# Output projection of a hybrid decoder block as seven block products, twelve of fourteen low parts made by VectorE

**Trace summary.** How to read it: one execution, slowest core, us unless ns; L and a number is a source line. 1 busy time by engine, 2 the same in 40 slices (tenths; PEclk the granted TensorE clock), 3 DMA queues, 4 the chain that set the end, 5 groups by cost and what they waited for, 6 DMA issues and landing times.

```text
span 430.0 us, 7479 instructions
## 1 busy us (share of the span) xinstructions
PE 412.2 (96%) x2768; PEld 339.7 (79%) x2768; DVE 264.7 (62%) x633; ACT 204.2 (47%) x402; POOL 202.8 (47%) x261
## 2 busy tenths in 40 slices
PE   5899999999999999899999999999999999999994
PEld 5788887888778877677787878788788878878994
DVE  2769998799989999998989711321331331331444
ACT  6744587823434667877756532212222222231533
POOL 0364352464269712227152465665665565565630
PEclk9999999999999999999999999999999999999998
DMA  8995992623931455101010127542333333233105
GB/s 286 147 257 163 152 277 71 189 78 98 291 62 40 99 93 156 50 1 24 28 51 2 49 58 273 159 112 88 96 99 96 99 98 99 98 98 99 49 3 194
DMA packets 71747, 48.19 MB, mean 112 GB/s; under 512 B 20368, under 2 KB 67104, under 8 KB 71712
## 3 DMA queue, kind: packets, MB, share of 16 engines
q1 hardware_dynamic: 71408, 47.39, 42.6%
q10 hardware_dynamic: 304, 0.33, 0.2%
HBM read 43.20 MB, written 4.19 MB: 110 GB/s over the span
## 4 chain that ended last, share of the span: by engine, by line
PE 66%; DVE 25%; issue 3%; ACT 3%; POOL 1%; DMA 1%; DVEq 0%; POOLq 0%; ACTq 0%
PE bank L1089 19%; PE bank L1091 18%; PE bank L1090 18%; DVE bank L1502 6%; DVE X L1502 5%; DVE prob L1841 3%; PE bank L1372 3%; PE bank L1393 3%; PE bank L1354 2%; DVE prob L1864 2%; DMA ident<-in_ident 1%; DVE X L1722 1%; DVE probT L1850 1%; PE bank L1385 1%; DVE flat_k L1676 1%
## 5 line engine op out<-in xcount | busy, mean ns | idle before, releaser
L736 POOL TENSOR_TENSOR w_lo<-raw,w_hi 128x256 fp32r<-128x256 f32 (+2 forms) x220 | 165.1, 782 | 141.7 <-ACT w_hi L787 130.6
L1089 PE MATMUL bank<-hT_lo,w_hi 128*128 128x512 f32 x288 | 114.9, 399 | 2.3 <-DVE hT_lo L1542 1.1
L1091 PE MATMUL bank<-hT_hi,w_hi 128*128 128x512 f32 x288 | 112.4, 390 | 0.0
L1090 PE MATMUL bank<-hT_hi,w_lo 128*128 128x512 f32 x288 | 112.2, 390 | 0.0
L787 ACT ACTIVATE w_hi<-raw 128x1024 fp32r<-128x1024 f32 (+2 forms) x56 | 58.5, 1044 | 65.8 <-PE bank L1091 65.0
L1089 PEld LDWEIGHTS bank<-hT_lo,w_hi 128*128 128x128 f32 x288 | 54.0, 188 | 16.0 <-issue 3.0
L1091 PEld LDWEIGHTS bank<-hT_hi,w_hi 128*128 128x128 f32 x288 | 54.1, 188 | 11.6
L1090 PEld LDWEIGHTS bank<-hT_hi,w_lo 128*128 128x128 f32 x288 | 54.1, 188 | 10.3
L999 ACT ACTIVATE prob<-prob,nmax 128x128 f32<-128x128 f32 (+2 forms) x64 | 35.1, 552 | 11.4 <-DVE nmax L1841 11.3
L1048 ACT ACTIVATE tmp<-bank 128x512 f32<-128x512 f32 x16 | 9.5, 597 | 60.0 <-PE bank L1091 57.6
L1913 DVE SCALAR_TENSOR_TENSOR tmp<-tmp,bank 128x512 f32<-128x512 f32 x8 | 5.5, 688 | 49.6 <-ACT tmp L1048 49.6
(11 more groups left out here) (253 smaller groups left out, 749.1 us busy)
## 6 DMA issues: line engine op xcount, KB each, us to landing
raw<-in_w_in SPq DMA_DIRECT2D x28, 512.0 KB, 3.8
raw<-in_w_in SPq DMA_DIRECT2D x16, 256.0 KB, 3.9
raw<-in_w_out SPq DMA_DIRECT2D x8, 512.0 KB, 3.7
x_sb<-in_x SPq DMA_DIRECT2D x4, 512.0 KB, 5.2
raw<-in_w_proj_s SPq DMA_DIRECT2D x4, 512.0 KB, 3.4
raw<-in_w_proj_nsa SPq DMA_DIRECT2D x8, 256.0 KB, 4.0
r_sb<-in_x SPq DMA_DIRECT2D x1, 2048.0 KB, 8.6
out<-r_sb SPq DMA_DIRECT2D x7, 256.0 KB, 2.3
```

The lines of the kernel that those rows point to most:

```text
L736: ins = nc.gpsimd.tensor_tensor(lo[:, ks, cs], whole[:, ks, cs], hi[:, ks, cs].bitcast(F32), ALU.subtract)
L1089: nc.tensor.matmul(dst, w[0], x[1], start=first, stop=False, skip_group_check=True)
L1090: nc.tensor.matmul(dst, w[1], x[0], start=False, stop=False, skip_group_check=True)
L1091: return nc.tensor.matmul(dst, w[0], x[0], start=False, stop=last, skip_group_check=True)
```

**Timings so far.**

| what | value |
|---|---|
| time, median of 3 | 431.74 us |
| the profiled execution's own time | 431.85 us |
| its span, first to last instruction | 430.0 us |
| mean granted TensorE clock | 0.996 |
| busy: PE (TensorE matmul) | 412.2 us (96%) |
| busy: DVE (VectorE) | 264.7 us (62%) |
| busy: ACT (ScalarE) | 204.2 us (47%) |
| busy: POOL (GpSimd) | 202.8 us (47%) |
| addition of a 128x512 bank to the residual, L1929 | 692 ns each |
| moved by DMA | 48.19 MB, mean 112 GB/s |

**Task.**

```python
    for l in range(DEPTH):                      # DEPTH = 1, T = 512 tokens, D_MODEL = 1024
        h = rmsnorm(x, norm_g[l])
        proj = h @ w_in[l]
...
        branch_a = (o_nsa * jax.nn.silu(gate_nsa)) @ w_proj_nsa[l]
...
        branch_b = (o_s5 * jax.nn.silu(gate_s5)) @ w_proj_s5[l]
        mg_a, mg_b = jnp.split(mg, N_BRANCHES, axis=-1)
        merged = jax.nn.sigmoid(mg_a) * branch_a + jax.nn.sigmoid(mg_b) * branch_b
        x = x + merged @ w_out[l]
    return rmsnorm(x, final_g)
```

**Change tried.**

```diff
-    b += [(f"wa{n}", 1) for n in range(4)]
-    b += [(f"wo{q}_{h}", 1) for q in (2, 3) for h in range(2)]
+    b += [(f"wo{n}_{h}", 0) for n in ("11", "21", "22") for h in range(2)]
...
+PRODUCTS = ("P1", "P7", "P2", "P6", "P4", "P5", "P3")
+PIECE_PLACE = ("oT", "w0", "w1", "h0", "h1", "h2", "h3", "oT", "w0", "w1", "h0", "h1", "h2", "h3")
+PIECE_BEHIND = ("A7", "MA6", "MA7", "MA7", "MA7", "MA7", "MA7", "P1_1", "P1_1", "P7_1", "P7_1", "P2_1", "P2_1", "P6_1")
+LOW_ON_VECTOR = tuple(range(2, 14))
+LOW_ON_GPSIMD = tuple(p for p in range(14) if p not in LOW_ON_VECTOR)
...
+    for n, reads_of in (("P1", (1, 1)), ("P7", (1, 1)), ("P2", (1, 1)), ("P5", (1, 2))):
+        for t in range(2):
+            pj(f"{n}_{t}", reads_of[t])
+    for n, base, reads_n in (("P6", "P1", 3), ("P4", "P7", 1)):
+        for t in range(2):
+            use(f"{n}_{t}", jobs[f"{base}_{t}"][0], reads_n)
+    use("P3_0", jobs["P5_0"][0])
+    for n, base in (("P3_1a", "P2_0"), ("P3_1b", "P2_1")):
+        use(n, jobs[base][0])
...  (loads)
+                if name in ("mgb2", "pa1", "mga3", "mgb4"):
+                    if name == "mgb2":
+                        sp.wait_ge(f_split, 4)
+                    w_out_block((0, 2, 3, 1)[("mgb2", "pa1", "mga3", "mgb4").index(name)])
...  (GpSimd, behind the last weight split)
+            for p in LOW_ON_GPSIMD:
+                (hi, lo), whole = piece_parts(p), piece_whole(p)
+                pl.wait_ge(piece_high, p + 1)
+                for part in range(4):
+                    k, cs = part // 2, slice(256 * (part % 2), 256 * (part % 2) + 256)
+                    ins = nc.gpsimd.tensor_tensor(lo[:, k, cs], whole[:, k, cs], hi[:, k, cs].bitcast(F32), ALU.subtract)
+                ins.then_inc(low_on_gpsimd, 1)
...  (ScalarE)
+            def high_part(p):
...
+                wait_fill(ac, PIECE_BEHIND[p])
+                nc.scalar.activation(piece_parts(p)[0], piece_whole(p), ACT.Copy).then_inc(piece_high, 1)
...  (TensorE)
+            for product in ("P1", "P7"):
+                pe.wait_ge(m_split, 4)
+                for half in range(2):
+                    for t in range(2):
+                        job = f"{product}_{t}"
+                        if half == 0:
+                            open_bank(pe, job)
+                        ins = piece_products(product, half, t, bk(job)[:, :], every, half == 0, half == 1)
...
+            for product in ("P2", "P6", "P4", "P5"):
...
+            pe.wait_ge(s4_split, 4)
+            open_bank(pe, "P3_0")
...
+            for job, cols in (("P3_1a", slice(0, 256)), ("P3_1b", slice(256, 512))):
...  (VectorE)
+            def left_difference(d):
+                s3, here = s_whole[:, 0, :], merged_whole[d]
+                tt(s3, here[:, 0:256], here[:, 256:512], SUB)
+                return split_sum(s3, m_hi[:, d, 256:512], m_lo[:, d, 256:512])
+            def left_sums(d):
+                k, above, here = d - 4, merged_whole[d - 4], merged_whole[d]
+                s1, s2 = s_whole[:, 0, :], s_whole[:, 1, :]
+                tt(s1, above[:, 256:512], here[:, 256:512], ADD)
+                tt(s2, s1, above[:, 0:256], SUB)
+                split_sum(s_whole[:, :, :].rearrange("p a b -> p (a b)"), f_hi[:, k, :], f_lo[:, k, :]).then_inc(s_split, 1)
+                V.tensor_tensor(here[:, 0:256], here[:, 0:256], s2, SUB).then_inc(s4_made, 1)
...
+            def low_part(p):
+                (hi, lo), whole = piece_parts(p), piece_whole(p)
+                ve.wait_ge(piece_high, p + 1)
+                V.tensor_tensor(lo, whole, hi.bitcast(F32), SUB).then_inc(low_on_vector, 1)
...  (round dp of the merge, behind the B tiles)
+                if dp == 3:
+                    left_sums(4)
+                    left_sums(5)
+                    right_combination("P6")
+                    right_combination("P4")
...
+                    if d < 4:
+                        ins = left_difference(d)
...
+                    if d == 6:
+                        left_sums(6)
+                if dp == 2:
+                    right_combination("P5")
+                    right_combination("P7")
...
+            left_sums(7)
+            low_part(2)
+            low_part(3)
+            low_part(4)
+            low_part(5)
...
+            for t in range(2):
+                add_product(f"P1_{t}", t, low)
+            low_part(6)
+            low_part(7)
+            for t in range(2):
+                add_product(f"P7_{t}", 2 + t, high)
+            low_part(8)
+            low_part(9)
+            for t in range(2):
+                add_product(f"P2_{t}", t, low, [(f"P1_{t}", 1)])
+            low_part(10)
+            low_part(11)
+            low_part(12)
+            ve.wait_ge(fin_sq, 2)
+            times_gain(slice(0, 2), low)
+            for t in range(2):
+                add_product(f"P6_{t}", 2 + t, low)
+                add_product(f"P6_{t}", 2 + t, high, [(f"P7_{t}", 1)])
+                add_product(f"P6_{t}", t, high)
+            low_part(13)
+            for t in range(2):
+                add_product(f"P4_{t}", 2 + t, low, [(f"P6_{t}", 1)])
+            ve.wait_ge(fin_sq, 4)
+            mean_so_far(slice(0, NT), ssq4[:, :, 0])
+            times_gain(slice(2, 4), low)
+            add_product("P5_0", 2, high, [("P6_0", 2)])
...
```

More of the change, by code:

```diff
@@ L394, in build_program @@
         kc_zero = sem("kcT_zeroed")
+        b_blocks_in = [sem(f"w_out_{n}_in") for n in ("11", "21", "12", "22")]
+        piece_high, low_on_gpsimd, low_on_vector, t_made, s_split, s4_made, s4_high, s4_split = (sem(n) for n in (
+            "piece_high_done", "piece_low_on_gpsimd", "piece_low_on_vector", "w_out_combination_made", "merged_combination_split",
+            "s4_made", "s4_high_done", "s4_split"))
         w1_in, compressed = [sem("w1_even_in"), sem("w1_odd_in")], sem("compressed")
@@ L508, in split_views, with piece_of_block, piece_parts, piece_whole @@
             dims = wdims(name)
-            if name == "wo3_1":
-                return [f[:, 0:2, :].rearrange("p a t -> p (a t)").rearrange("p (k n) -> p k n", n=dims[1]) for f in (f_hi, f_lo)]
             return [view(w, slot(name), dims) for w in (w_hi, w_lo)]
+        PLAIN = dict(P1="11", P2="21", P3="22")
+        COMBINED = ("P5", "P7", "P6", "P4")
+        def piece_of_block(name):
+            return next(2 * PRODUCTS.index(p) + int(name[5]) for p in PLAIN if PLAIN[p] == name[2:4])
+        def piece_parts(p):
+            place = PIECE_PLACE[p]
+            if place == "oT":
+                return oT_hi[:, 2:4, :], oT_lo[:, 2:4, :]
+            n = int(place[1])
+            if place[0] == "w":
+                s = slot(("mga6", "mga7")[n])
+                return view(w_hi, s, (2, 512)), view(w_lo, s, (2, 512))
+            return hT_hi[:, 2 * n:2 * n + 2, :], hT_lo[:, 2 * n:2 * n + 2, :]
+        def piece_whole(p):
+            product, h = PRODUCTS[p // 2], p % 2
+            if product in PLAIN:
+                return view(raw, block_at[f"wo{PLAIN[product]}_{h}"] % NRAW, (2, 512))
+            return dict(P7=b12, P6=b22, P4=b21, P5=b11)[product][:, 2 * h:2 * h + 2, :]
+        def wait_piece_low(eng, p):
+            if p in LOW_ON_VECTOR:
+                eng.wait_ge(low_on_vector, LOW_ON_VECTOR.index(p) + 1)
+            else:
+                eng.wait_ge(low_on_gpsimd, LOW_ON_GPSIMD.index(p) + 1)
+        def wait_read(eng, job, n):
+            b, before, _, _ = J[job]
+            eng.wait_ge(drained[b], before + n)
+        s4_hi, s4_lo = (o[:, 0:2, :].rearrange("p a t -> p (a t)").rearrange("p (k n) -> p k n", n=256) for o in (oT_hi, oT_lo))
         ctx.enter_context(nc.allow_non_contiguous_dma(reason="small parameter vectors, one element per partition"))
@@ L589, in c_loads, with w_out_block @@
                     load(c_nat[:, r], a[n][0].rearrange("g c p -> (g c) p").rearrange("(t q) p -> q t p", q=P), c_in)
+            def w_out_block(n):
+                w = a["w_out"][0].rearrange("(kt p) n -> p kt n", p=P)
+                rows, cols = n % 2, n // 2
+                sp.dma_start((b11, b21, b12, b22)[n][:, :, :], w[:, 4 * rows:4 * rows + 4, 512 * cols:512 * cols + 512])\
+                    .then_inc(b_blocks_in[n], 16)
             def const_loads():
@@ L611, in _ @@
                         sp.wait_ge(lo_done, split_at[before] + 1)
+                    elif before[:2] == "wo":
+                        wait_piece_low(sp, piece_of_block(before))
                     else:
@@ L770, in _ @@
                     nc.gpsimd.memset(v_blk[:, :, :], 0.0).then_inc(vz_done, 1)
+            for p in LOW_ON_GPSIMD:
[5 more added lines that the diff above has]
+                ins.then_inc(low_on_gpsimd, 1)
+                if p == 1:
+                    for k in range(4):
+                        pl.wait_ge(s4_high, k + 1)
+                        nc.gpsimd.tensor_tensor(s4_lo[:, k, :], merged_whole[4 + k][:, 0:256], s4_hi[:, k, :].bitcast(F32),
```

(139 more changed lines are left out.)

167 lines of the change are left out of this document (85 added, 82 removed).

**Predicted.** TensorE sets the pace in the last stage: minus 5.6 us of matmul, plus 4 at P7, 1 at P3 and up to 1 at the tail, about level; 1 to 2 us of split stalls on top gave 432.8 us, range 429.3 to 437.0.

**Outcome.** Run time went up by 1.2%.

The changed kernel took 437.08 us (median of 4 runs, 436.44 to 437.24) against 431.85 us before: ratio 1.0116, 95% interval 1.0099 to 1.0134, so 1.2% slower. The profiled execution spans 435.3 us, 5.3 us more than before. Busy VectorE rose from 264.7 to 315.8 us, TensorE fell from 412.2 to 408.9 us, and the mean granted clock from 0.996 to 0.987.

The account below looks back on a forecast made before the run.

Parts of the forecast that it names:

- Matmuls removed, 5.6 us: Last stage on TensorE: output projection of 43.7 us, then 38.1 us after the change, so about 5.6 us less matmul.
- The wait at P7, 4 us: Third piece's low part ready on VectorE at 387 us, P1 ending at 383: TensorE stalls about 4 us.
- The tail, near 6 us, and 1 us at P3: End of kernel: P3 waits about 1 us for P5's addition; the tail behind the last matmul stays near 6 us.
- some fourteen additions, 10 us: VectorE's remaining work after the third piece's low part includes fourteen 512-wide additions or so, 10 us.
- GpSimd's splits stretched by VectorE's new sums, 1 to 2 us: Earlier than the last stage: GpSimd's splits, run beside VectorE's new sums, stretch further and stall TensorE 1 to 2 us.
- The strongest way to the other side: VectorE keeps 1.23 us a pass, splits still fit, P7 stall under 3 us: 429.8 us; faster overall given 0.29.

**Why the prediction was right in direction and short in size.**

**Main cause.** The change takes 6.5 us of matmuls from TensorE and puts 30 us of work more on VectorE between 370 and 430 us (53.5 instead of 23.2 us busy), 51 us over the whole kernel. VectorE works in order, and so TensorE waits 5.3 us at product P7 for VectorE's low part of the third piece. It loses 2.2 us more because its clock falls to half in that wait. Behind the last addition of product P4, another 14.9 us of additions, gains and roots and 3.1 us of store follow in series. The kernel took 437.08 us instead of 431.85 us.

That it is VectorE's load and not one badly placed wait is shown by two runs. With VectorE reordered so that P7 did not wait, TensorE waited 6.5 us at P3 instead, and the time fell by 1.9 us only, to 435.14 us. With that order and four low parts moved to GpSimd as well it took 432.64 us, 4.4 us less than the changed kernel, though the move of the four alone gave nothing (437.64 us). With VectorE's late load kept, P4's last addition could be brought from 417.3 us to 415.2 us by the order and to 414.9 us by filling TensorE's wait, and to 410.8 us only by relieving VectorE too.

By the traces the sum is: minus 6.5 us of matmuls, minus 0.9 us for two waits for GpSimd of the kernel before that are gone, plus 2.1 us in the last merge round, 1.0 us at the second piece of P1, 5.3 us at P7, 2.2 us by the clock and 2.4 us in the tail (what lies behind TensorE's last matmul), minus 0.25 us ahead of that round: some 5.4 us, against 5.3 us of longer span.

**The direction, and its reason.** The prediction said slower as the likelier outcome, at 432.8 us, because VectorE would keep P7 waiting and give the matmuls' gain back. That is what the trace shows. The size is short: it forecast 1.1 us more than the 431.74 us it started from, and the change cost 5.2 us. The measured 437.08 us lies at the very edge of the stated range of 429.3 to 437.0 us (by the ratio of 1.0116, 431.74 us become 436.7 us), and it is there in part by luck: misses of 3 us on the other side (0.9 us more of matmuls removed, 0.9 us of old waits gone, 1 us at P3 that did not come) offset part of what was left out. Point by point:

- *Matmuls removed, 5.6 us.* Under-sized. Back to back, 256-wide matmuls start 0.12 us apart, not the 0.114 us that was worked out from the count in a window: 192 and 96 make 44.8 us, 24 and 156 make 38.3 us, so 6.5 us. The count takes in matmuls that stand across the window's edges; the start times give the distance. Two waits of the kernel before, of 0.34 and 0.60 us, went as well, and the prediction had not counted them. The second wait and the distance in the kernel before:

```profile
412.34 0.36 PE L1089 MATMUL bank<-w_lo,m_hi 128*128 128x256 f32 x1 [0.60 <-POOL f_lo L736]
412.53 0.28 PE L1090 MATMUL bank<-w_hi,m_lo 128*128 128x256 f32 x1
412.65 0.28 PE L1091 MATMUL bank<-w_hi,m_hi 128*128 128x256 f32 x1
```

- *The wait at P7, 4 us.* Right in cause, small in size: 5.3 us. VectorE's passes over 128x1024 beside GpSimd took 1.6 to 1.8 us each where alone 1.22, and the low part was ready at 391.5 us, not 387; P1 itself ended later, at 386.4 instead of 383 us, by 1.9 us of later start and a wait of 1.0 us for its second piece.
- *What the wait does to the clock.* Missing. The first eleven matmuls from the wait on started 0.43 us apart, at a granted clock of 0.68 over the 10 us from 390 us on. With the wait filled by 22 matmuls of no use the clock stayed at 1.00 and the kernel took 434.75 us, 2.3 us less: 2.2 us of the outcome are the clock. This alone is half of what the prediction was short.
- *The tail, near 6 us, and 1 us at P3.* Both missed. In the changed kernel P3 did not wait, since TensorE was late itself, but 8.4 us lay behind the last matmul instead of 6.0. The prediction judged VectorE's remaining work as about as long as TensorE's and took no difference at the end. It also counted some fourteen additions, 10 us; there are eighteen over 128x512 and two over 128x256, 13.1 us. The series of additions, squares, roots and gains for four tiles between VectorE and ScalarE is 14.9 us behind P4's last addition, with 3.1 us of store 18.0 us. TensorE's P5 and P3 took 11.2 us, and with a tail of 6.0 us would have ended the kernel some 17 us behind P4.
- *GpSimd's splits stretched by VectorE's new sums, 1 to 2 us.* Right in cause, low in size: 2.1 us in the last merge round and 1.0 us more at P1's second piece, whose split took 4.1 us. Cutting short VectorE's four passes for P5 and P7 took two of GpSimd's splits from 4.75 and 5.14 us back to 3.83 and 2.81 us and moved TensorE forward by 1.2 us.

The strongest way to the other side (the splits still fit, VectorE's passes take 1.23 us, 429.8 us) did not come about: passes ran at 1.22 us only once GpSimd was idle, and by then the delay had been built up.

GpSimd's pass over 128x256 took 0.73 us alone and 1.72 us beside VectorE's passes over 128x1024, and such a VectorE pass took 1.22 us alone and 1.58 to 1.76 us beside GpSimd. The Trainium skill, "SBUF — State Buffer", section "Who interferes with whom", says that a VectorE instruction with two SBUF inputs contends with a GpSimd instruction that reads SBUF, over ports that the two share and that are locked by one at a time. The trace agrees in the main: the 1.72 us are GpSimd's own 0.73 us and 1.0 us of wait, a little less than VectorE's whole pass. It also agrees in what is not slowed: the addition from a bank (one SBUF input) took 0.68 us beside GpSimd and 0.69 us alone.

What stays open: whether a version of the seven products beats the kernel before. The best of the runs is 0.2% slower (ratio 1.0020, 1.0010 to 1.0029), and VectorE still had 50.0 us of work in the 60 us from 370 us on. No run changed the series behind P4's last addition.

**What to carry to other kernels.**

A scheme that trades matmuls for additions must be costed on the engine that adds, over the whole stretch to the end and in its order: 6.5 us of TensorE against 30 us on VectorE is a bad trade when VectorE then has hardly any slack. Once an engine is full, moving one of its tasks shows the wait elsewhere, so judge such a move by the engine's last instruction and not by the wait that vanished; and count what a TensorE wait of several microseconds costs behind it as well. Last, when work is put beside GpSimd, cost it with both engines' stretched durations.

**What the runs showed of the hardware that was not expected.**

An idle time of 5.3 us on TensorE brought its granted clock from 2.4 to 1.2 GHz: 512-wide matmuls started 0.43 us apart, for eleven starts, and 0.23 us apart again after. The same idle time cost less in another run: with the sums for P5 and P7 cut short, seven starts were slow behind 5.3 us, 1.5 us lost instead of 2.2. A wait of 6.5 us at P3 in the kernel with the other VectorE order slowed twelve starts, and one of 2.9 us, in the kernel with that order and four low parts on GpSimd, seven. The waits of 0.6 to 1.0 us never did, and one of 2.2 us (with the third and fourth pieces' low parts on GpSimd) did not. The Trainium skill, "TensorE: Matmul & The Clock Gate", section "What's actually happening", lists two states of this clock, 1.2 and 2.4 GHz; the two distances here, 0.43 and 0.23 us, agree.

Tiny VectorE instructions are stretched beside GpSimd as well: a step over 128x4 elements took 0.17 us alone and 0.62 to 0.65 us with GpSimd's splits beside it (in the kernel with the other VectorE order and four low parts on GpSimd), so a series of small dependent steps at the end of a kernel pays for each.
